# Modulation as rows in four column strips, with the gates projected once, in the front stage of a hybrid diffusion block

## The edit

A chunk of modulation is turned round. The silu vectors become the stationary operand, padded with zeros to 32 columns, and the block of `mod_w` moves, 512 columns at a time. The eight k-blocks go to four column strips of the array, two each, so the result is four partial rows in PSUM (`mod_rows`). VectorE (chunks 0 to 3) or ScalarE (4 to 11) copies the bank to `mrow`, and four matmuls against `qsum`, a 0/1 matrix that sums the strips, turn the rows into columns (`mod_cols`). Columns of a late chunk are made after the task that follows its rows. The ring slot is released by the rows.

The 16 gate columns are loaded straight into `gate_w`, now 32 wide with zeros, and projected once, in the same four strips. ScalarE copies the partial sums to `grow`, and each gate task is two matmuls against `gsum`, which sums the strips and picks the rows. The matrices are built by GpSimd. The small vector loads are issued by ScalarE, and no longer by SP ahead of the ring loads.

```diff
@block.sync
-            sp.wait_ge(vec_zero, 1)
-            ... (19 loads of vec_rows, now in @block.scalar, ahead of its first activation)
                 elif old >= 0:
-                    sp.wait_ge(ring_used, [mod_at(c) for c in range(MODS)].index(old) + 1)
+                    sp.wait_ge(mrow_mm, [mod_at(c) for c in range(MODS)].index(old) + 1)
...
-            sp.dma_start(wgi[:, :, :], win_v[:, :, 4 * MLW:RW0]).then_inc(gate_in, 16)
             sp.wait_ge(wg_ok, 1)
+            sp.dma_start(wg[:, :, 0:16], win_v[:, :, 4 * MLW:RW0]).then_inc(gate_in, 16)
@block.gpsimd
-            g.wait_ge(gate_in, 16)
-            nc.gpsimd.tensor_copy(wg[:, :, 0:4], wgi[:, :, 0:4])
-            nc.gpsimd.tensor_copy(wg[:, :, 32:36], wgi[:, :, 8:12]).then_inc(wg_ok, 1)
-            g.wait_ge(proj_mm, 1)
-            nc.gpsimd.tensor_copy(wg[:, :, 0:4], wgi[:, :, 4:8])
-            nc.gpsimd.tensor_copy(wg[:, :, 32:36], wgi[:, :, 12:16]).then_inc(wg_ok, 1)
+            link(nc.gpsimd.memset(gsum[:], 0.0))
+            link(nc.gpsimd.tensor_copy(qsum[:], ident[:, 0:2]))
+            for j in range(1, 4):
+                link(nc.gpsimd.tensor_tensor(qsum[:], qsum[:], ident[:, 32 * j:32 * j + 2], ALU.add))
+            for f_ in range(2):
+                for d_ in range(2):
+                    to, of = gsum[:, f_, 32 * d_:32 * d_ + 4], 8 * d_ + 4 * f_
+                    for j in range(4):
+                        link(nc.gpsimd.tensor_tensor(to, to, ident[:, 32 * j + of:32 * j + of + 4], ALU.add))
+            g.sem_inc(wg_ok, 1)
@block.tensor
-                for j in range(4):
-                    for k in range(KD):
-                        last = pe.matmul(ps[:, b, 2 * (at + j):2 * (at + j) + 2], slot(n)[:, k, j * P:(j + 1) * P],
-                                         csil[:, :, k], start=(k == 0), stop=(k == KD - 1))
-                last.then_inc(ring_used, 1)
+                if c >= 1:
+                    pe.wait_ge(mrow_ok, c)
+                for k in range(KD):
+                    j = k % 4
+                    last = pe.matmul(ps[32 * j:32 * j + 32, 6, :], csil[:, k, :], slot(n)[:, k, :], start=(k < 4), stop=(k >= 4))
+                last.then_inc(mrow_mm, 1)
+            def mod_cols(c):
+                at = 4 * c
+                pe.wait_ge(mrow_ok, c + 1)
+                pe.wait_ge(wg_ok, 2)
                 for j in range(4):
+                    last = pe.matmul(ps[:, 7, 256 + 2 * (at + j):256 + 2 * (at + j) + 2], mrow[:, c % 2, j * P:(j + 1) * P], qsum[:], start=True, stop=True)
                 last.then_inc(ring_used, 1)
             for c in range(MOD1):
-                modulation(c)
+                mod_rows(c)
+                if c >= 1:
+                    mod_cols(c - 1)
+            mod_cols(MOD1 - 1)
...
+            pe.wait_ge(gate_in, 16)
+            for k in range(KD):
+                j = k % 4
+                pe.matmul(ps[32 * j:32 * j + 32, 4, :], wg[:, k, :], xnl[:, k, :], start=(k < 4), stop=(k >= 4))
+            for k in range(KD):
+                j = k % 4
+                last = pe.matmul(ps[32 * j:32 * j + 32, 5, 0:TC], wg[:, k, :], xnc[:, k, :], start=(k < 4), stop=(k >= 4))
+            last.then_inc(gpart_mm, 1)
             for i, (kind, j, n, c0, w) in enumerate(tasks):
+                if late > MOD1 and i >= 1 and tasks[i - 1][2] is not None and i - 1 == last_of[tasks[i - 1][2]]:
+                    mod_cols(late - 1)
                 if n is not None and i == last_of[n]:
-                    modulation(late)
+                    mod_rows(late)
...
+                    pe.wait_ge(gpart_ok, 1)
+                    pe.matmul(ps[0:w, b0, :], gsum[:, j, :], grow[:, TC:TT], start=True, stop=True)
+                    pe.matmul(ps[0:w, b1, 0:TC], gsum[:, j, :], grow[:, 0:TC], start=True, stop=True).then_inc(proj_mm, 1)
+                    continue
@block.scalar
+            a.wait_ge(gpart_mm, 1)
+            a.copy(grow[:, TC:TT], ps[:, 4, :])
+            a.copy(grow[:, 0:TC], ps[:, 5, 0:TC]).then_inc(gpart_ok, 1)
...
+                if n is not None and i == last_of[n]:
+                    a.wait_ge(mrow_mm, late + 1)
+                    if late >= 2:
+                        a.wait_ge(ring_used, late - 1)
+                    a.copy(mrow[:, late % 2, :], ps[:, 6, :]).then_inc(mrow_ok, 1)
+                    late += 1
@block.vector
+            take_mod(0)      # each: wait for mod_rows(c), copy bank 6 to mrow
+            take_mod(1)
+            take_mod(2)
             v.wait_ge(root_ok, 1)
...
+            take_mod(3)
             v.wait_ge(ring_used, MOD1)
```

More of the change, by code:

```diff
@@ L106, in front @@
         xnc = m.sb("xn_context", [P, KD, TC])
-        csil = m.sb("silu_c", [P, 2, KD])
+        csil = m.sb("silu_c", [P, KD, 32])
+        mrow = m.sb("mod_rows", [P, 2, 512])
+        qsum = m.sb("quadrant_sum", [P, 2])
+        gsum = m.sb("gate_sum", [P, 2, 36])
         ss = m.sb("row_squares", [P, NL + NC])
@@ L114, in front @@
         bsrc = m.sb("bcast_source", [P, 44])
-        wg = m.sb("gate_w", [P, KD, 36])
-        wgi = m.sb("gate_w_in", [P, KD, 16])
+        wg = m.sb("gate_w", [P, KD, 32])
         gb = m.sb("gate_bias", [36, 2])
@@ L120, in front @@
         acc = zst
+        grow = zst[:, 0, :]
         junk = zst[:, 0:2, :].rearrange("p a b -> p (a b)")[:, 0:D]
@@ L135, in front @@
         act_chain = m.sem("act_chain")
+        csil_zero, mrow_mm, mrow_ok, gpart_mm, gpart_ok = (m.sem(x) for x in ("csil_zero", "mod_row_mm", "mod_row_ok", "gate_part_mm", "gate_part_ok"))
         col = keep["col"]
@@ L232, in _ @@
             link(nc.gpsimd.memset(ident[:], 0.0))
-            nc.gpsimd.affine_select(out=ident[:], in_=ident[:], compare_op=ALU.not_equal, fill=1.0, base=0,
-                                    pattern=[[-1, P]], channel_multiplier=1).then_inc(ident_ok, 1)
+            link(nc.gpsimd.affine_select(out=ident[:], in_=ident[:], compare_op=ALU.not_equal, fill=1.0, base=0,
+                                         pattern=[[-1, P]], channel_multiplier=1))
+            g.sem_inc(ident_ok, 1)
+            nc.gpsimd.memset(csil[:], 0.0).then_inc(csil_zero, 1)
+            nc.gpsimd.memset(wg[:], 0.0)
             nc.gpsimd.memset(keep["eps"][:], EPS)
@@ L259, in _, with mod_rows @@
             pe.wait_ge(silu_ok, 1)
-            def modulation(c):
+            def mod_rows(c):
                 n = mod_at(c)
-                b, at = (6, 4 * c) if c < MOD1 else (7, 4 * (c - MOD1))
                 pe.wait_ge(ring_in[n % SLOTS], 16 * (n // SLOTS + 1))
+                if c >= 1:
[8 more added lines that the diff above has]
+                pe.wait_ge(wg_ok, 2)
                 for j in range(4):
-                    for k in range(KD):
-                        last = pe.matmul(ps[:, b, 2 * (at + j):2 * (at + j) + 2], slot(n)[:, k, j * P:(j + 1) * P],
-                                         csil[:, :, k], start=(k == 0), stop=(k == KD - 1))
+                    last = pe.matmul(ps[:, 7, 256 + 2 * (at + j):256 + 2 * (at + j) + 2], mrow[:, c % 2, j * P:(j + 1) * P], qsum[:], start=True, stop=True)
                 last.then_inc(ring_used, 1)
             for c in range(MOD1):
-                modulation(c)
+                mod_rows(c)
+                if c >= 1:
+                    mod_cols(c - 1)
+            mod_cols(MOD1 - 1)
             for k in range(KD):
@@ L302, in _ @@
                 else:
-                    wsrc = wg if kind == "gate" else slot(n)
+                    wsrc = slot(n)
                     for k in range(KD):
@@ L309, in _ @@
                 last.then_inc(proj_mm, 1)
+            mod_cols(MODS - 1)
             pe.wait_ge(bsrc_ok, 1)
@@ L315, in _ @@
         def _(a):
+            a.wait_ge(vec_zero, 1)
+            nvec = 0
+            for name, (tile, at, n) in VECS.items():
+                if name in ("mu_prev", "mu_next"):
+                    j = 0 if name == "mu_prev" else 1
+                    mu = t["rw_mu"][0, j]
+                    a.dma_start(vrow[at:at + 15, tile, :], mu[0:1920].rearrange("(r p) -> r p", p=P)).then_inc(vec_in, 16)
+                    a.dma_start(vrow[at + 15:at + 16, tile, 0:32], mu[1920:1952].rearrange("(r p) -> r p", r=1)).then_inc(vec_in, 16)
+                    nvec += 2
+                    continue
+                src = {"c": lambda: t["c"][0], "c_ctx": lambda: t["c_ctx"], "final_g": lambda: t["final_g"]}.get(name, lambda: t[name][0])()
+                if len(src.shape) == 2:
+                    src = src.rearrange("a b -> (a b)")
+                a.dma_start(vrow[at:at + n, tile, :], src.rearrange("(r p) -> r p", p=P)).then_inc(vec_in, 16)
+                nvec += 1
+            assert nvec == NVEC
             a.wait_ge(cols_ok, 1)
-            a.activation(csil[:, 0, :], cv("c", 0, 8), ACT.Silu)
-            a.activation(csil[:, 1, :], cv("c_ctx", 0, 8), ACT.Silu).then_inc(silu_ok, 1)
+            a.wait_ge(csil_zero, 1)
+            a.activation(csil[:, :, 0], cv("c", 0, 8), ACT.Silu)
```

(16 more changed lines are left out.)

10 lines of the change are left out of this document (4 added, 6 removed).

## The computation

```python
m_lat = silu(c)     @ mod_w + mod_b          # mod_w: 1024 x 6144, six vectors of 1024
m_ctx = silu(c_ctx) @ mod_w + mod_b
sh1, sc1, g1, sh2, sc2, g2 = split(m_lat, 6)
u_c = (rmsnorm(ctx, norm1_g) * (1 + csc1) + csh1) @ w_in
u_l = (rmsnorm(x,   norm1_g) * (1 + sc1)  + sh1)  @ w_in
# columns of w_in: q, k, v, o of the mLSTM (512 each), 16 gate columns, 1952 columns for RWKV-7
# then: mLSTM, RWKV-7, output projection, expert-choice mixture of 16 experts, final rmsnorm
```

## Where the time went without the edit

| | |
|---|---|
| runs | 3067.4, 3069.97, 3076.23 us; median 3069.97 |
| span of the profiled execution | 3070.6 us; no other time of it is given, so it is set beside the median |
| TensorE matmul busy | 2441.6 us (80%) |
| TensorE weight load busy | 1374.6 us (45%) |
| VectorE, ScalarE, GpSimd busy | 691.2, 448.5, 279.8 us |
| front stage | from 0 to about 484 us |

### Its profile

The page is one execution under the profiler, slowest core; times in us unless marked ns, Lnnn a source line. Parts: engine busy times, 40 slices in busy tenths (PEclk is TensorE's granted clock), DMA queues, the critical chain, the costliest instruction groups (busy, mean ns, idle before and its releaser), DMA issues.

```text
span 3070.6 us, 41742 instructions
## 1 busy us (share of the span) xinstructions
PE 2441.6 (80%) x16757; PEld 1374.6 (45%) x16757; DVE 691.2 (23%) x1246; ACT 448.5 (15%) x964; POOL 279.8 (9%) x472
## 2 busy tenths in 40 slices
PE   7999996638868778687848787978888787888874
PEld 7555663427648467385432232323223232322322
DVE  0110225545273262542240010101001010100103
ACT  1110002122133131221010010100001010100101
POOL 0000001026115042070000000000000000000000
PEclk9998896858759578587859898999999899999987
DMA  5112110000000000000518999999999999999993
GB/s 215 72 58 110 68 65 1 1 11 3 2 1 3 1 1 3 0 3 1 193 55 325 392 374 392 388 391 391 389 392 390 391 387 391 392 388 392 387 393 133
DMA packets 274124, 609.69 MB, mean 199 GB/s; under 512 B 7414, under 2 KB 41396, under 8 KB 274004
## 3 DMA queue, kind: packets, MB, share of 16 engines
q1 hardware_dynamic: 273140, 604.69, 52.8%
q0 software_dynamic: 864, 3.15, 0.3%
HBM read 605.72 MB, written 2.10 MB: 198 GB/s over the span
## 4 chain that ended last, share of the span: by engine, by line
PE 26%; DMA 20%; DVE 2%; ACT 1%; issue 1%; SPq 1%; ACTq 0%; DVEq 0%; POOL 0%; POOLq 0%
DMA expert_ring<-in_exp_w_dram 20%; PE moe_psum L1405 14%; PE moe_psum L1429 5%; PE moe_psum L1386 2%; PE moe_psum L1351 2%; PE moe_psum L1447 2%; SPq L1320 1%; ACT hidden_T L1501 1%; PE moe_psum L1363 0%; PE moe_psum L1417 0%; PE moe_psum L1343 0%; PE moe_psum L1392 0%; PE moe_psum L1390 0%; PE moe_psum L1453 0%; PE moe_psum L1357 0%
## 5 line engine op out<-in xcount | busy, mean ns | idle before, releaser
L1405 PE MATMUL moe_psum<-expert_ring,tokens_of_pair 128*64 128x512 f32 (+1 forms) x3072 | 676.6, 597 | 161.1 <-DMA expert_ring<-in_exp_w_dram 161.1
L1405 PEld LDWEIGHTS moe_psum<-expert_ring,tokens_of_pair 128*64 128x64 f32 x3072 | 240.6, 146 | 598.9 <-issue 450.1
L1429 PE MATMUL moe_psum<-expert_ring,hidden_T 128*64 128x512 f32 x1408 | 335.2, 617 | 64.5 <-ACT hidden_T L1501 45.5
L1603 DVE TENSOR_TENSOR hidden<-silu_out,moe_psum 64x512 f32<-64x512 f32 x96 | 62.0, 645 | 1148.0 <-ACT silu_out L1493 1148.0
L1493 ACT ACTIVATE silu_out<-moe_psum 64x512 f32<-64x512 f32 x96 | 53.2, 555 | 1129.7 <-PE moe_psum L1405 1129.7
L1429 PEld LDWEIGHTS moe_psum<-expert_ring,hidden_T 128*64 128x64 f32 x1408 | 100.7, 140 | 227.5 <-issue 171.8
L305 PE MATMUL front_psum<-xn_latent,w_ring 128*128 128x512 f32 (+1 forms) x384 | 180.9, 630 | 0.0
L267 PEld LDWEIGHTS front_psum<-silu_c,w_ring 128*128 128x128 f32 x768 | 132.6, 274 | 7.8 <-issue 7.6
L267 PE MATMUL front_psum<-silu_c,w_ring 128*128 128x2 f32 x768 | 131.8, 309 | 4.8 <-DMA w_ring<-in_mod_w_dram 4.8
L854 POOL TENSOR_TENSOR merge_a<-gram,merge_masks 64x256 f32<-64x256 f32 x144 | 110.8, 770 | 241.0 <-DVE gram L1178 223.6
L305 PEld LDWEIGHTS front_psum<-xn_latent,w_ring 128*128 128x128 f32 (+1 forms) x384 | 76.0, 200 | 93.8 <-issue 93.3
(11 more groups left out here) (363 smaller groups left out, 2521.9 us busy)
## 6 DMA issues: line engine op xcount, KB each, us to landing
expert_ring<-in_exp_w_dram SPq DMA_DIRECT2D x240, 2048.0 KB, 18.8
expert_ring<-in_exp_w_dram SPq DMA_DIRECT2D x48, 1024.0 KB, 16.6
w_ring<-in_mod_w_dram SPq DMA_DIRECT2D x12, 2048.0 KB, 8.0
w_ring<-in_w_in_dram SPq DMA_DIRECT2D x7, 2048.0 KB, 12.4
expert_ring<-in_w_out_dram SPq DMA_DIRECT2D x2, 2048.0 KB, 10.5
x_tokens<-in_x_dram POOLq DMA_DIRECT2D x4, 512.0 KB, 5.4
h_tokens<-in_x_dram SPq DMA_DIRECT2D x1, 2048.0 KB, 18.0
out_dram<-h_tokens SPq DMA_DIRECT2D x1, 2048.0 KB, 6.6
```

The lines of the kernel that those rows point to most:

```text
L1405: last = pe.matmul(ps[64 * i:64 * i + 64, HB[s_ % 2], 0:w], xs[:, k, 64 * e:64 * e + 64], slot(n)[:, k * w:(k + 1) * w], start=(k == 0), s ...
L1429: last = pe.matmul(ps[64 * hf:64 * hf + 64, YB[e], :], hidT[:, 4 * j + f, :], slot(n)[:, f * D + hf * 512:f * D + hf * 512 + 512], start=( ...
L1603: vv.tensor_tensor(hid[:, s_ % 2, 0:w], sg[:, s_ % 2, 0:w], ps[64:P, HB[s_ % 2], 0:w], ALU.mult).then_inc(sem("hid_ok"), 1)
```

## Forecast, written ahead of the run

The prediction took the front stage to be bound by TensorE work laid end to end. Savings of 71 (late chunks), 14.6 (gates) and 34 (start), written as 119 us, off the 3070.6 us span gave 2952, range 2935 to 2980.

## Timing with the edit

Change in run time: -4.1%.

The changed kernel takes 2944.92 us (median; 2940.89 to 2949.47) against 3073.1 us: a ratio of 0.959, interval 0.956 to 0.962. The forecast was 2952 in a range of 2935 to 2980. The profiled execution took 2941.27 us, 1.7 us over its span of 2939.6, which is 131.0 us shorter than the span before.

A forecast was written before the change was run, and what follows sets the result against it.

The forecast's parts named there:

- Late chunks: Eight modulation chunks inside the weight blocks: 94 us removed on TensorE, 23 added, 71 us saved.
- late chunks' lower bound: Low end for the eight late modulation chunks: written as 65 us less with no overlap, or 41 less from strips alone.
- four-way overlap: Row matmuls in four column strips run side by side: 16 records in 1.7 us, against 6.9 without overlap.
- Gates: First gate matmul to first projection matmul: 21.4 us becomes 6.8 with one four-strip pass, saving 14.6.
- Start: First four chunks up to the transposes: transposes begin at 39 us and not 73, saving 34; bounds 18 to 42.
- The bandwidth argument: At the start, transfers are limited by DMA bandwidth, so moving the vector loads gives about 1 to 2 us, not 7.
- opening reading: Until about 480 us TensorE is busy nearly all the time and DMA engines are at a fifth of capacity or below.
- End: Last columns step, 0.8 us, runs beside the last task's evacuation and shift; nothing on the path.
- Behind the stage: Everything after the front stage is moved earlier as a block; no gain of its own was counted.
- overlap by two: Rival: only two column strips run side by side; 20 us less gained, time 2972; chance 0.10.
- no overlap: Rival: column strips do not run side by side; 41 + 7.8 + 16 us less gained, about 3017; chance 0.05.
- clock rival: TensorE stays at 1.2 GHz in the front stage, doubling about 282 us of projections; 3114 with all of it; chance 0.02.

The follow-up runs named there:

- spread: Kernel before, with each late chunk's 32 modulation matmuls put four at a time between the projection matmuls of the task behind it; 3041.6 us, ratio 0.988.
- vec_back: Changed kernel with the small vector loads back on SyncE's queue ahead of the weight loads; 2951.2 us, ratio 0.960.
- vec_only: Kernel before with only the 19 small vector loads moved from SyncE's queue to ScalarE's; 3072.9 us, ratio 0.999.
- warm: Changed kernel with nine unused matmuls in the gaps where TensorE waits for the first chunks' data; 2943.8 us, ratio 0.957.
- warm_longer: Changed kernel with unused matmuls in the first chunks' gaps, eight instead of two in the last gap; 2943.3 us, ratio 0.958.
- two_strips: Changed kernel with the k-blocks in two column strips, in modulation rows and gate pass; 2970.4 us, ratio 0.966.
- one_strip: Changed kernel with all eight k-blocks in one column strip, in modulation rows and gate pass; 3015.0 us, ratio 0.980.
- the longer series: Changed kernel with the row matmuls of the eight late chunks done four times over, strips in turn; 2984.1 us in one run.

## Review

### Why the prediction was right

*Late chunks* (71 us forecast, 71.2 measured): removed work as read; each chunk now costs 1.86 + 0.81 + 0.1 = 2.8 us for 2.9. The late chunks' lower bound is misworded there: 8 x 8.1 = 65 us is what the eight would cost without overlap, and the loss is the 41 named beside it. The open choice was four-way overlap, and one, two and four strips show it directly. The clock stays at 1.00 as forecast, and spread shows that this is about 30 us of the sum.

*Gates* (14.6 forecast, 14.9 measured), the exposed wait on ScalarE's copy 1.07 us for 1.5.

*Start* (34 forecast, 34.5 measured): the fourth load went out at 24.7 for 25, its data came at 32.6 for 33, the transposes began at 38.6 for 39. The bandwidth argument for the moved vector loads holds in vec_back (1.9 us, not 7.1); the 1.8 us of vec_only only agree. What I had not seen is that the clock in this stretch is not always low: rows took 3.55, 1.92, 3.56 and 2.58 us. The steps from the fourth chunk's data to the transposes were also not as forecast: 6.1 us as rows 3.4, an exposed copy 1.0 and 8 column records 1.7; measured 5.9 us as rows 2.5 and 16 column records 3.4, since the third chunk's columns stand there too and cover the copy (35.12, x16 above). The errors cancel, so the closeness of this sum is in part luck. The forecast's opening reading, DMA at a fifth or below until 480 us, is too low for two stretches, 0.63 from 0 to 60 us and 0.37 from 240 to 300; TensorE did not wait for data in the second, and the first is counted in this part.

*End* (nothing on the path): the last columns step ran beside the evacuation; the last transpose is 3.65 us behind the last columns step's start.

*Behind the stage* (nothing forecast, 10.4 us measured in the profiled execution): this is the one term that was mis-sized. The three parts add up to 119.6 us (written as 119), and 120.6 were measured at the stage's last transpose; the span fell by 131.0. Over all runs the kernel gained 128 us by the medians. Chance in the later stages comes near the size of this term: 8 us between executions of the changed kernel, 11 between warm and warm_longer. That it is all of the term is not shown, and no run isolated the part that belongs to the change.

The rivals: overlap by two and no overlap are refuted, and their prices were near (20 us forecast, two_strips later by 15.6 at the last transpose and 25 in time; 65 forecast, one_strip 63.8 and 70). The price of the clock rival was added up wrongly: 2952 and 282 more are 3234 and not 3114. It did not matter, as the clock stayed at 1.00. The Trainium skill, "TensorE: Matmul & The Clock Gate", section on packing small matmuls, would let weight loads overlap only with another row group: no run agrees, as 16 rows with their loads take 4 steps of 0.43. Its factor of 3.07 for four row strips would have made 1.7 us into 2.2; measured are 7.05/1.92 = 3.7, and in the longer series four strips do four times the work of one strip in the same time (7.07 against 7.05 us).

### What to carry to other kernels

A product with few output vectors (here two) belongs on the stationary side, with the weights moving, and its contraction spread over four column strips: 2.8 us a chunk, columns included, for 9 to 14 here, because a 128x128 weight load for two moving columns costs as much as the load and brings the clock down. Where that form has to stay, put it between full-width matmuls: in spread about 30 us, a quarter of the gain, came from the clock alone. Count moved issue time only if the transfers are not already limited by bandwidth: here 7.1 us of it were worth 1.9.

### What the runs showed that I had not expected

- TensorE runs strips ahead of program order. With a strip's records directly behind each other, four per strip cost nothing (1.94 us against 1.92), sixteen cost 22.59 against 7.07 us; about four matmul records of a busy strip are looked past.
- The clock column of a trace reads 1.00 at the start whatever the clock is: rows of the same form took 3.55 and 1.92 us in stretches that it calls 1.00 (the first two below). From the third on it tells them apart.

```profile
15.00:20.00 5.00, 3.90 (x18) 0.89 (x18) 0.59 (x2) 0.74 (x3) 0.00 (x0) 1.00 1.03 412
20.00:25.00 5.00, 3.22 (x28) 1.39 (x24) 1.38 (x2) 4.63 (x9) 0.00 (x0) 1.00 1.05 409
25.00:30.00 5.00, 3.00 (x16) 0.59 (x16) 0.00 (x0) 3.42 (x6) 0.00 (x0) 0.69 1.09 372
```

- Identical late stages differ by more than 10 us between executions (2574.6 to 2587.8 us, once 2599.0), and eight identical late chunks by 4.5 us, the chunks through the time at which the clock falls.
